# Interleaving the steps of neighbouring head pairs in stick-breaking attention

### What does this kernel compute?

```
def stick_breaking_attention(q, k, v):
    ...
    for i in range(T // SB_QBLOCK):
        ...
        z = jnp.einsum('bqhd,bkhd->bhqk', q[:, q0:q1], k[:, :q1]).astype(jnp.float32) * scale
        ...
        strict = k_pos[None, :] < q_pos[:, None]
        log_1m = jnp.where(strict, -jax.nn.softplus(z), 0.0)
        later = lax.cumsum(log_1m, axis=3, reverse=True) - log_1m
        w = jnp.where(strict, jnp.exp(jax.nn.log_sigmoid(z) + later), 0.0)
        outs.append(jnp.einsum('bhqk,bkhd->bqhd', w.astype(v.dtype), v[:, :q1]))
```

### What does the change do?

The 16 steps are taken in another order, written out as a table `SB`: the first step of a pair (width 128) now comes ahead of the preceding pair's last step (width 512). All three engines follow the table. Since a step's predecessor in its pair can now be two steps back, `sLs` has four buffers in place of three, and a helper finds the predecessor. `sv_room` shifts three arrays in SBUF to make room. No instruction is added or removed.

```diff
-                    sLs = n.get("sLs", [P, 3, 2, 3 * P])
+                    sLs = n.get("sLs", [P, 4, 2, 3 * P])
...
+        SB = [(0, 3), (0, 2), (0, 1), (1, 3), (0, 0), (1, 2), (1, 1), (2, 3), (1, 0), (2, 2), (2, 1), (3, 3), (2, 0), (3, 2), (3, 1), (3, 0)]
+        SB_END = [SB.index((t, 0)) for t in range(4)]
+
         def sb_step(n):
-            j = TT - 1 - n % TT
-            return n // TT, j, T - j * P
+            t, j = SB[n]
+            return t, j, T - j * P
+
+        def sb_before(n):
+            t, j = SB[n]
+            return SB.index((t, j + 1))
+
+        def sb_sums_until(n):
+            return sum(j > 0 for t, j in SB[:n + 1])
...
-                    act.wait_ge(S.spv_done, SBN * l + TT * t + TT)
+                    act.wait_ge(S.spv_done, SBN * l + SB_END[t] + 1)
...
-                    if n % TT == 2 and n > TT:
-                        sb_upper(n // TT - 1)
+                    if n - 2 in SB_END:
+                        sb_upper(SB_END.index(n - 2))
...
-                    L, Ls = sL[:, n % 2], sLs[:, n % 3]
+                    L, Ls = sL[:, n % 2], sLs[:, n % 4]
...
-                            o = dve.tensor_tensor(Ls[:, :, P:w], L[:, :, P:w], sLs[:, (n - 1) % 3, :, 0:w - P], ALU.add)
+                            o = dve.tensor_tensor(Ls[:, :, P:w], L[:, :, P:w], sLs[:, sb_before(n) % 4, :, 0:w - P], ALU.add)
...
-                    if n % TT == 3 and n > TT:
-                        sb_lower(n // TT - 1)
+                    if n - 3 in SB_END:
+                        sb_lower(SB_END.index(n - 3))
...
-                        pe.wait_ge(S.Ls_ready, (TT - 1) * 4 * l + (TT - 1) * t + TT - 1 - j)
+                        pe.wait_ge(S.Ls_ready, (TT - 1) * 4 * l + sb_sums_until(sb_before(n)))
```

More of the change, by code:

```diff
@@ L198, in build @@
                         nPT = m.get("nPT", [P, 2, 2, T])
+                        m.get("sv_room", [P, T])
                         sv = m.get("sv", [P, TT, 8 * HD])
@@ L1716, in z_minus_sums @@
                     if j < TT - 1:
-                        pe.wait_ge(S.Ls_ready, (TT - 1) * 4 * l + (TT - 1) * t + TT - 1 - j)
+                        pe.wait_ge(S.Ls_ready, (TT - 1) * 4 * l + sb_sums_until(sb_before(n)))
                         for hf in range(2):
-                            pe.matmul(pair[n % 3][:, hf, P:w], negones[:, :], sLs[:, (n - 1) % 3, hf, 0:w - P], start=False, stop=True, skip_group_check=True)
+                            pe.matmul(pair[n % 3][:, hf, P:w], negones[:, :], sLs[:, sb_before(n) % 4, hf, 0:w - P], start=False, stop=True, skip_group_check=True)
                     for hf in range(2):
```

### What does the profiler show before the change?

One profiled execution on the slowest core, in us unless ns is written; L12 is line 12 of the kernel. 1 busy time (PEld: TensorE's weight loads), 2 busy tenths in 40 slices (PEclk: granted clock), 3 DMA queues, 4 the chain that ended last, 5 costly groups with the idle time before them and its releaser, 6 DMA issues.

```text
span 3145.3 us, 40673 instructions
## 1 busy us (share of the span) xinstructions
PE 2929.5 (93%) x14437; PEld 2289.0 (73%) x14437; DVE 1164.5 (37%) x1551; ACT 1288.0 (41%) x1707; POOL 1156.5 (37%) x256
## 2 busy tenths in 40 slices
PE   7998998999989989998999989999498999999997
PEld 5864686888768755886887768887296778678886
DVE  5154214555132362125553054430304531354422
ACT  5356443555235366434553233322224353333332
POOL 2410253344544200542445524455131325434453
PEclk9999998999999999999999989999699999999998
DMA  6210132233335100332332323322221213323322
GB/s 147 86 30 1 40 104 83 80 93 88 89 91 110 54 2 3 98 101 67 98 102 74 103 74 98 95 83 75 73 86 32 71 41 96 101 67 93 98 83 73
DMA packets 441756, 242.34 MB, mean 77 GB/s; under 512 B 39158, under 2 KB 440246, under 8 KB 441654
## 3 DMA queue, kind: packets, MB, share of 16 engines
q1 hardware_dynamic: 438320, 240.13, 27.6%
q10 hardware_dynamic: 3334, 0.85, 0.2%
HBM read 238.48 MB, written 2.70 MB: 77 GB/s over the span
## 4 chain that ended last, share of the span: by engine, by line
PE 60%; issue 27%; POOL 6%; DVE 3%; ACT 2%; DVEq 1%; SPq 1%; POOLq 0%; DMA 0%; ACTq 0%
PE pair L1459 54%; POOL wlo L454 6%; SPq L405 1%; PE pair L1641 1%; DVEq L970 1%; PE pair L1662 1%; DVE x L972 0%; ACT bP L775 0%; PE pair L1679 0%; PE pair L1721 0%; DVE nstat L1155 0%; DVE pair L968 0%; DVEq L973 0%; PE pair L1719 0%; PE pair L1877 0%
## 5 line engine op out<-in xcount | busy, mean ns | idle before, releaser
L454 POOL TENSOR_TENSOR wlo<-raw,whi 128x2048 fp32r<-128x2048 f32 x251 | 1156.2, 4606 | 1955.1 <-ACT whi L469 1955.1
L1459 PE MATMUL pair<-hh,whi 128*128 128x512 f32 (+1 forms) x2256 | 885.9, 393 | 35.4 <-DVE hl L944 23.0
L1459 PE MATMUL pair<-hl,whi 128*128 128x512 f32 (+1 forms) x2256 | 883.0, 391 | 0.0
L1459 PE MATMUL pair<-hh,wlo 128*128 128x512 f32 (+1 forms) x2256 | 882.8, 391 | 0.0
L469 ACT ACTIVATE whi<-raw 128x2048 fp32r<-128x2048 f32 x251 | 480.0, 1913 | 512.2 <-PE pair L1459 462.7
L1459 PEld LDWEIGHTS pair<-hh,whi 128*128 128x128 f32 (+1 forms) x2256 | 425.4, 189 | 135.8 <-DVE hl L944 22.8
L1459 PEld LDWEIGHTS pair<-hl,whi 128*128 128x128 f32 (+1 forms) x2256 | 425.5, 189 | 90.1
L1459 PEld LDWEIGHTS pair<-hh,wlo 128*128 128x128 f32 (+1 forms) x2256 | 425.0, 188 | 90.7
L1270 DVE TENSOR_TENSOR a2lo<-tmp,a2hi 128x512 f32 x44 | 200.0, 4546 | 79.5 <-ACT a2hi L760 79.5
L983 DVE COPY branch<-pair 128x512 f32 x32 | 22.1, 692 | 463.9 <-ACT sq L515 358.9
L1459 PE MATMUL pair<-a1hi,whi 128*128 128x512 f32 x352 | 139.7, 397 | 3.6 <-DVE a1lo L1248 3.6
(11 more groups left out here) (307 smaller groups left out, 3852.1 us busy)
## 6 DMA issues: line engine op xcount, KB each, us to landing
raw<-in_w_in SPq DMA_DIRECT2D x122, 512.0 KB, 4.1
raw<-in_w_up SPq DMA_DIRECT2D x88, 512.0 KB, 4.8
raw<-in_ffn_w_gate SPq DMA_DIRECT2D x44, 512.0 KB, 4.0
raw<-in_ffn_w_up SPq DMA_DIRECT2D x44, 512.0 KB, 5.2
raw<-in_w_out SPq DMA_DIRECT2D x24, 512.0 KB, 4.4
raw<-in_w_down SPq DMA_DIRECT2D x32, 384.0 KB, 3.6
raw<-in_ffn_w_down SPq DMA_DIRECT2D x32, 384.0 KB, 3.6
raw<-in_w_down SPq DMA_DIRECT2D x32, 320.0 KB, 4.0
```

What stands on the lines that cost most here:

```text
L454: pool.tensor_tensor(wlo[:, s, :], raw[:, s, :], whi[:, s, :].bitcast(f32), ALU.subtract).then_inc(lo_ready, 1)
L1459: o = pe.matmul(out, l, r, start=start and first, stop=stop and last)
```

### How fast was the old version?

| what | value |
|---|---|
| median of 3 runs | 3150.82 us (3149.11 to 3152.02) |
| profiled execution, its own time | 3147.1 us |
| its span, first to last instruction | 3145.3 us |
| TensorE busy | 2929.5 us, 93% |
| ScalarE busy | 1288.0 us, 41% |
| VectorE busy | 1164.5 us, 37% |
| GpSimd busy | 1156.5 us, 37% |
| mean granted TensorE clock | 0.97 |

### What did the forecast say?

The prediction took PE as the bound, its waiting time being what can change. Profiled 3147.1 us plus 9.6 for waits and 6.4 for clock falls gave 3163.1; with the median 3.7 above, 3167 us, range 3157 to 3174.

### Faster or slower?

The edit hardly moved the run time (+0.36%).

The changed kernel takes 3162.72 us in the median of 5 runs (3161.56 to 3168.4), the kernel before 3150.82: a ratio of 1.0036, with a 95% interval of 1.0025 to 1.0048. The change makes the kernel 11.9 us slower by the medians, slower as forecast, and 3162.72 lies within the range of 3157 to 3174. The profiled execution of the changed kernel took 3162.72 us as well, with a span of 3160.9; it has the same 40673 instructions.

The account below looks back on a forecast made before the run.

Parts of the forecast that it names:

- The waits: PE's waits for softplus sums in the stage: less cover for the chains adds 4.80 us a layer, +9.6 in both.
- The clock: PE's clock behind the six new 2.55 us waits: four falls at 1.6 us, +6.4 us; bounds 0 and 15.5.
- no fall: Rival: the six waits come in the two stages but the clock stays; 3160.4 us, chance 0.21.
- The sum: Whole kernel: profiled execution 3147.1 + 9.6 + 6.4 = 3163.1 us; median 3.7 above that, forecast 3167.
- A fall at each wait: Rival: all six waits bring a clock fall at layer 0's price, +15.5 us; 3176 us, chance 0.06.
- faster: Rival: softplus sums come before PE wants them, lateness behind the start vanishes, 15.2 us less; 3135.6 us, chance 0.05.
- no change: Rival: the new waits eat a wait PE has anyway behind the stage; 3150.8 us, chance 0.06.

Follow-up runs that it names:

- fill_waits: The changed kernel with seven PE matmuls of zeros ahead of negones of the first three 512 steps: 3155.53 us, ratio 1.0018 to before.
- short_chain: The changed kernel with the exponential pass over only 128 columns of each head in the first three 512 steps: 3155.1 us, one run.
- scores_first: The changed kernel with PE's scores of step n + 2 ahead of the values of step n - 1: 3162.17 us, ratio 1.0026 to before.
- one_boundary: The changed kernel with only the first two pairs mixed, pairs three and four as before: 3148.23 us, ratio 1.0000 to before.
- lockstep_scores_first: The changed kernel with two pairs in step and scores of step n + 2 ahead of values of step n - 1: 3136.19 us.
- lockstep: The changed kernel with another table, two pairs in step (widths 128, 128, 256, 256 and so on): 3141.42 us, ratio 0.9971 to before.
- scores_first_fill: The kernel scores_first with four matmuls of zeros in each long wait and ahead of each of the stage's first two steps: 3147.91 us.

### Why was the prediction right, point by point?

**The waits.** Forecast: late by 2.71 us (2.55 idle) at three 512 steps a layer, by 1.01 (0.85 idle) at two 384 steps, not at all at the 256 steps past the first pair. Measured: 2.55 at all six, 0.78 at all four, none. The sum for a layer, forecast as 4.80, measures 4.75 where nothing disturbs the clock (72.18 in fill_waits against 67.43). short_chain shortens the chain and scores_first lengthens the cover, and the wait shrinks in both.

**The clock.** Forecast: four falls for six waits, 1.6 us each. Measured in the profiled execution: four for six. Layer 0 has no other fall, and its 75.57 against the 72.18 of fill_waits puts 3.39 us on two, 1.7 each. Layer 1's 76.67 puts 4.49 on three, the one at its start among them, 1.5 each. That the count came out at four is in part luck: I had no row for a share of two in three, and one_boundary has a fall behind one of its two such waits. I had left the fall at the start as it was in the earlier trace rows; it went from layer 0 to layer 1. That waits of up to 1.65 us leave the clock alone, as layer 1 of the kernel before suggested, does not hold either: the falls at the start stand behind 1.51. The Trainium skill, TensorE: Matmul & The Clock Gate, section "Why this matters for your kernels", advises against idle gaps of PE longer than these waits. The rival "no fall" took that to mean that shorter ones leave the clock alone; this trace disagrees, with 0.50 behind 2.55 us and, in scores_first, falls behind 1.83.

**The sum.** For the profiled execution I had 3163.1 us; it took 3162.72. That the two agree to 0.4 us is luck in part: the stages grew by 14.8 us where I had 16.0, and the rest of the span by 0.8 where I had nothing. The term that was mis-sized is the last one: I added 3.7 us because the median of the runs of before lay that far above its profiled execution, and carried this to the changed kernel, whose profiled execution is its median. It makes up 3.7 of the 4.1 us between the sum of 3166.8 and 3162.72. The old order's stages differ between profiles by a fall (70.01 and 67.43 in one, 70.18 and 70.12 in the other), so the profile of before may have had one fall fewer than most runs. But the time outside the stages varies between executions as well, by more than that; what the 3.7 is made of is not shown.

**The rivals.** "No fall" gave 3160.4 and lies nearer to the time than 3167 does; it fails on the profile, not on the median. "A fall at each wait", "faster" and "no change" are out. In the order of the change the softplus sums cannot come before PE wants them; in lockstep_scores_first they do, behind the start, because the cover grows past the chain; lockstep alone still waits, for 0.42 us at a 512 step.

### What carries over to other kernels?

When steps go round several engines in one fixed order, write down for each step the chain from its first product to its own use of it, and what the program of the bounding engine holds in between. A reordering helps where long steps cover long steps, as in lockstep, and hurts where it puts a short step behind a long one, however well it separates dependent steps. A wait costs more than its own length if the clock falls behind it (here some 1.7 us more on 2.55), so a gain in cover may not show until the idle time is gone or filled.

### What did the runs show of the hardware?

In the profiled executions the granted clock fell to its lower level behind 2.55 us of idle PE four times in six (the change) and once in two (one_boundary), behind 1.91 once in six (short_chain), behind 1.83 four times in six (scores_first), never behind the 1.04 us that fill_waits left at these places. At the stage's start, where PE idles for 1.27 us, does 0.7 us of matmuls and idles for 1.51, it fell in 11 of the 16 stages that have these two waits, and in neither stage of scores_first_fill, where they were cut to 0.41 and 0.65. So the length of one wait does not decide it; what picks the waits with a fall stays open. Cheap matmuls of zeros in the waits kept the clock at 1.00 where idle time had brought it to 0.89, and the stage was 7.2 us shorter, 68.4 in place of 75.6.
